# Moving the start of attention, the x tiles and the order of the projections in a hybrid decoder layer

**Trace summary.** One profiled execution on the slowest core, in us unless ns is written; L12 is line 12 of the kernel. 1 busy time (PEld: TensorE's weight loads), 2 busy tenths in 40 slices (PEclk: granted clock), 3 DMA queues, 4 the chain that ended last, 5 costly groups with the idle time before them and its releaser, 6 DMA issues.

```text
span 2441.4 us, 34075 instructions; the slowest of 8 cores (2411.5 to 2441.4 us)
## 1 busy us (share of the span) xinstructions
PE 1544.0 (63%) x9472; PEld 741.7 (30%) x9640; DVE 1127.1 (46%) x2164; ACT 1084.3 (44%) x1557; POOL 677.1 (28%) x535
## 2 busy tenths in 40 slices
PE   1588277742867529764546677875588836963883
PEld 1234133331433314332222333332233313421431
DVE  4234334452425525454124666543565426824753
ACT  0023146431655417753545687863689601500330
POOL 1100156343543325222001422112211033304323
PEclk9776589866878759996558898997899968986887
DMA  7441246213432345313100465442122352423332
GB/s 199 108 71 27 78 107 132 68 55 118 89 88 45 86 137 130 87 50 94 71 3 11 91 134 118 117 126 115 52 75 82 109 184 70 143 78 146 104 105 86
DMA packets 128346, 231.20 MB, mean 95 GB/s; under 512 B 25427, under 2 KB 35460, under 8 KB 126118
## 3 DMA queue, kind: packets, MB, share of 16 engines
q1 hardware_dynamic: 108886, 191.91, 25.3%
q0 software_dynamic: 19280, 37.10, 9.8%
HBM read 233.91 MB, written 32.15 MB: 109 GB/s over the span
## 4 chain that ended last, share of the span: by engine, by line
PE 36%; DVE 19%; issue 12%; DMA 12%; POOL 10%; ACT 9%; DVEq 1%; SPq 1%; ACTq 0%; POOLq 0%; another core or an unknown queue 0%
PE PP L726 26%; PE PP L730 7%; POOL ARENA L1854 6%; DMA ARENA<-xt 5%; DVE ARENA L1343 4%; DVE ARENA L1340 4%; DVE ARENA L1337 3%; DVE OACC L1340 3%; PE PP L798 2%; ACT ES L1152 2%; ACT ARENA L1152 2%; ACT WT L1152 2%; POOL ARENA L1915 2%; ACT SP L1152 2%; DMA VA<-w_ada 2%
## 5 line engine op out<-in xcount | busy, mean ns | idle before, releaser
L726 PE MATMUL PP<-ARENA 128*128 128x512 bf16 (+4 forms) x4306 | 973.4, 376 | 295.9 <-POOL ARENA L1898 129.0
L1854 POOL TENSOR_TENSOR ARENA<-ARENA 128x512 f32<-128x512 f32 (+2 forms) x286 | 443.3, 1554 | 1134.5 <-ACT ARENA L1152 302.2
L726 PEld LDWEIGHTS PP<-ARENA 128*128 128x128 bf16 (+3 forms) x4408 | 415.9, 102 | 814.7 <-issue 475.3
L1152 ACT ACTIVATE ES<-PP 128x1024 f32<-128x1024 f32 (+3 forms) x320 | 285.3, 892 | 401.2 <-PE PP L730 225.0
L1152 ACT ACTIVATE WT<-PP 128x1024 bf16<-128x1024 f32 (+3 forms) x320 | 285.4, 892 | 62.5 <-PE PP L730 60.8
L1152 ACT ACTIVATE SP<-ES 128x1024 bf16<-128x1024 f32 (+3 forms) x320 | 296.6, 927 | 0.1
L1152 ACT ACTIVATE ARENA<-ARENA 128x512 f32<-128x512 f32 (+1 forms) x330 | 207.7, 629 | 150.2 <-DVE ARENA L1340 126.4
L730 PE MATMUL PP<-SP,CBF 128*128 128x512 bf16 (+3 forms) x894 | 244.9, 383 | 14.4 <-ACT SP L1152 8.4
L726 PE MATMUL PP<-QT,KT 64*128 64x512 bf16 (+3 forms) x640 | 126.7, 383 | 172.0 <-ACT WT L1152 170.1
L1152 ACT ACTIVATE ARENA<-PP 128x512 f32<-128x512 f32 (+4 forms) x129 | 56.4, 465 | 309.5 <-PE PP L726 237.7
L798 PE MATMUL PP<-VA,WT 128*128 128x65 bf16 x2176 | 131.1, 203 | 28.8 <-DVE OACC L1340 28.4
(11 more groups left out here) (99 smaller groups left out, 1318.7 us busy)
## 6 DMA issues: line engine op xcount, KB each, us to landing
ARENA<-wd_s SPq DMA_DIRECT2D x132, 256.0 KB, 3.0
ARENA<-xt SPq DMA_DIRECT2D x96, 256.0 KB, 2.7
ARENA<-wg_s SPq DMA_DIRECT2D x66, 256.0 KB, 2.7
ARENA<-wu_s SPq DMA_DIRECT2D x66, 256.0 KB, 2.7
ARENA<-w_ada SPq DMA_DIRECT2D x64, 256.0 KB, 3.0
ARENA<-wfm POOLq DMA_DIRECT2D x48, 256.0 KB, 5.0
ARENA<-wtm POOLq DMA_DIRECT2D x12, 1024.0 KB, 8.7
ARENA<-w_down SPq DMA_DIRECT2D x44, 256.0 KB, 3.1
```

Of the source, the lines that this page charges most:

```text
L726: return e.matmul(out, lhsT=lhsT, rhs=rhs, start=start, stop=stop)
L1152: return e.activation(out=out, in_=in_, func=func, bias=bias, scale=scale)
L1854: return e.tensor_tensor(out=out, in0=in0, in1=in1, op=op)
```

**Old kernel.**

| | before |
|---|---|
| time, median of 3 runs | 2436.21 us (2434.97 to 2440.07) |
| time of the profiled execution | 2443.07 us |
| its span, slowest core (6) | 2441.4 us (cores 2411.5 to 2441.4) |
| TensorE matmul busy | 1544.0 us (63%) |
| VectorE busy | 1127.1 us (46%) |
| ScalarE busy | 1084.3 us (44%) |
| GpSimd busy | 677.1 us (28%) |
| HBM traffic over the span | 109 GB/s |
| mean granted TensorE clock, core 6 | 0.809 |

**Task.**

```python
def reference(x, c, w_ada, b_ada, w_in, gla_w_gate, gla_b_gate, sb_norm_g, gla_norm_g, w_out, ...):
    c_act = jax.nn.silu(c)                       # BATCH 4, SEQ 4096, D_MODEL 1024, DEPTH 1
    mod = c_act @ w_ada[l] + b_ada[l]
    shift_a, scale_a, gate_a, shift_f, scale_f, gate_f = jnp.split(mod[:, None, :], N_MOD, axis=-1)
    h = x * (1.0 + scale_a) + shift_a
    y = hybrid_mixer(h, w_in[l], ...)
    x = layer_norm(DEEPNORM_ALPHA * x + (1.0 + gate_a) * y, ln1_g[l], ln1_b[l])
    h = x * (1.0 + scale_f) + shift_f
    y = conv_glu_ffn(h, w_ff_gate[l], w_ff_up[l], conv_w[l], conv_b[l], w_down[l])
    return layer_norm(DEEPNORM_ALPHA * x + (1.0 + gate_f) * y, ln2_g[l], ln2_b[l])

def hybrid_mixer(h, w_in, ...):
    proj = h @ w_in
    sb_q, sb_k, sb_v, g_q, g_k, g_v, g_lr, g_r = jnp.split(proj, split_at, axis=-1)
    # stick-breaking attention, 8 heads x 64: w_ts = beta_ts * prod_{s<j<t}(1 - beta_tj), beta = sigmoid(q.k/8)
    o_sb = stick_breaking_attention(heads(sb_q, 8), heads(sb_k, 8), heads(sb_v, 8))
    o_sb = head_rms_norm(o_sb.transpose(0, 2, 1, 3)).reshape(B, S, SB_WIDTH) * sb_norm_g
    log_a = jax.nn.log_sigmoid(g_lr @ gla_w_gate + gla_b_gate) / GLA_GATE_TEMP
    # gated linear attention, 4 heads, key 64, value 128, chunks of 64, state carried from chunk to chunk
    o_gla = gla_chunked(heads(g_q, 4), heads(g_k, 4), heads(g_v, 4), heads(log_a, 4))
    o_gla = head_rms_norm(o_gla.transpose(0, 2, 1, 3)).reshape(B, S, GLA_V_WIDTH) * gla_norm_g
    o_gla = o_gla * jax.nn.silu(g_r)
    return jnp.concatenate([o_sb, o_gla], axis=-1) @ w_out
```

**Patch.**

- The plan starts attention behind 16 conversions, projection K0, four V blocks, eight more conversions and Q0. The rest of the first tile's projections go into the stream between units.
- Later tiles go in the order K, V (with the GLA steps left from the tile before), gates, Q, R (with the first 12 GLA slots). The conversions of the next tile are woven into Q and R.
- The last tile's remaining GLA slots stand beside the halo units.
- x tiles: 16 lie in space of K and V that isn't used yet, the next ones in nine slots, seven of which also lie there; the last eight tiles use two slots.
- The rows of `w_ada` for the first modulation come in eight loads of 1 MB from two queues. The other modulation sums (`mc`) move from GpSimd to VectorE. The swish products (`srm`) move from VectorE to GpSimd.
- The output weights and the first `xq` rows are loaded ahead of the switch to the second layout of the arena.

The core of the diff:

```diff
-FM_NAMES = ["LR", "GK0", "GK1", "GQ0", "GQ1", "Q0", "Q1", "Q2", "Q3", "K0", "K1", "K2", "K3"]
-FM_IX = {n: i for i, n in enumerate(FM_NAMES)}
-TM_NAMES = ["GV", "R", "V"]
+W_ORDER = ["LR", "GK0", "GK1", "GQ0", "GQ1", "Q0", "Q1", "Q2", "Q3", "K0", "K1", "K2", "K3"]
+W_IX = {n: i for i, n in enumerate(W_ORDER)}
+FM_FIRST = ["K0", "Q0", "K1", "Q1", "K2", "Q2", "K3", "Q3", "LR", "GK0", "GK1", "GQ0", "GQ1"]
+FM_LATER = ["K0", "K1", "K2", "K3", "LR", "GK0", "GK1", "GQ0", "GQ1", "Q0", "Q1", "Q2", "Q3"]
+FM_NAMES = {t: FM_LATER if t else FM_FIRST for t in range(4)}
+FM_IX = {(t, n): 13 * t + i for t in range(4) for i, n in enumerate(FM_NAMES[t])}
+TM_NAMES = ["V", "GV", "R"]
+TM_SRC = [2, 0, 1]
 
...
 NSTG = 2
-NXT = 2
+GLA_EARLY = 12
+NXT = 9
+NXT_OWN = 2
+XSLOT, XUSE, XPREV = {}, {}, {}
+_uses = {}
+for _i in range(16, 96):
+    _s = (_i - 16) % NXT if _i < 88 else (_i - 88) % NXT_OWN
+    XSLOT[_i], XUSE[_i] = _s, _uses.get(_s, (0, None))[0]
+    XPREV[_i] = _uses.get(_s, (0, None))[1]
+    _uses[_s] = (XUSE[_i] + 1, _i)
+XNEXT = {p: i for i, p in XPREV.items() if p is not None}
...
+def conversions(t):
+
+    return [("cv", 12 * t + i) for i in range(12)]
+
+
+def own_rows(t):
+
+    return [[("tm", t, "R", j), ("sr", 4 * t + j), ("srm", 4 * t + j)] for j in range(4)]
+
+
+def woven(main, extra):
+
+    out, k = [], 0
+    for i, g in enumerate(main):
+        g = list(g)
+        while k < len(extra) * (i + 1) // len(main):
+            g.append(extra[k])
+            k += 1
+        out.append(g)
     return out
 
 
-def macro_heavy(t):
-    return [("fm", t, f"K{h}", hf) for h in range(4) for hf in range(2)] + [("tm", t, "V", j) for j in range(8)]
+def first_tile():
+
+    cv = conversions(0)
+    head = cv[0:8] + [("cvh",), ("fm", 0, "K0", 0), ("fm", 0, "K0", 1)] + [("tm", 0, "V", j) for j in range(4)]
+    head += cv[8:12] + [("fm", 0, "Q0", 0), ("hfm", "Q0")]
+    rest = [[("tm", 0, "V", j)] for j in range(4, 8)]
+    for h in (1, 2, 3):
+        rest += [[("fm", 0, f"K{h}", 0)], [("fm", 0, f"K{h}", 1)], [("fm", 0, f"Q{h}", 0), ("hfm", f"Q{h}")]]
+    rest += [[("fm", 0, n, hf)] for n in ("LR", "GK0", "GK1") for hf in range(2)]
+    rest += [[("fm", 0, n, 0), ("hfm", n)] for n in ("GQ0", "GQ1")]
+    rest += [[("tm", 0, "GV", j)] for j in range(8)]
+    return head, rest
+
+
+def keys_values(t):
+
+    out = [[("fm", t, f"K{h}", hf)] for h in (0, 1, 2) for hf in range(2)]
+    out += [[("tm", t, "V", j)] for j in range(8)]
+    return out + [[("fm", t, "K3", hf)] for hf in range(2)]
+
+
+def gla_inputs(t):
+
+    out = [[("fm", t, n, hf)] for n in ("LR", "GK0", "GK1") for hf in range(2)]
+    return out + [[("tm", t, "GV", j)] for j in range(8)]
+
+
+def queries(t):
+
+    return [[("fm", t, f"Q{h}", 0)] for h in range(4)]
+
+
+def beside(main, slots, first=0):
+
+    out, k = [], 0
+    for i, g in enumerate(main):
+        want = len(slots) * max(0, i + 1 - first) // max(1, len(main) - first)
+        g = list(g)
+        while k < want:
+            g += slots[k]
+            k += 1
+        out.append(g)
+    return out
 
...
 def h_steps():
     out = []
     for u in range(17):
+        g = []
         if u < 16:
-            out += [("hz", u), ("he", u)]
+            g += [("hz", u), ("he", u)]
         if u > 0:
-            out.append(("hv", u - 1))
+            g.append(("hv", u - 1))
         if u < 16:
-            out += [("hn", u), ("hw", u)]
-    out += [("hF",), ("hR",), ("hM",), ("hQ",), ("hT",), ("hO", 0), ("hO", 1), ("hS",), ("hRR",), ("hN",), ("hX",)]
-    return out
+            g += [("hn", u), ("hw", u)]
+        out.append(g)
+    end = [("hF",), ("hR",), ("hM",), ("hQ",), ("hT",), ("hO", 0), ("hO", 1), ("hS",), ("hRR",), ("hN",), ("hX",)]
+    return out, end
 
...
+    head, rest = first_tile()
+    for s in head:
         pl.add(s, step_weight(s), step_jobs(s))
+    r_rows = own_rows(0) + [[("hr",), ("hsr",), ("hsrm",)]]
+    groups_p = rest
     gla = macro_gla(0)
-    hv = macro_heavy(0)
-    for i, s in enumerate(hv):
-        pl.add(s, step_weight(s), step_jobs(s))
-        for g in gla[i:i + 1]:
-            for s2 in g:
-                pl.add(s2, step_weight(s2), step_jobs(s2))
-    gla = gla[len(hv):]
-
-
-    stream = [list(g) for g in gla]
-    groups_p = []
+    groups_p += beside(woven(r_rows, conversions(1)[:8]), gla[:GLA_EARLY])
     for t in range(1, 4):
-        groups_p += [[s] for s in macro_head(t)]
-        hv, gl = macro_heavy(t), macro_gla(t)
-        n = max(len(hv), len(gl))
-        for i in range(n):
-            g = []
-            if i < len(hv):
-                g.append(hv[i])
-            if i < len(gl):
-                g += gl[i]
-            groups_p.append(g)
-
-    np_, qi = len(groups_p), 0
+        gi = gla_inputs(t)
+        groups_p += beside(woven(keys_values(t), conversions(t)[8:]), gla[GLA_EARLY:])
+        groups_p += gi + [[("fm", t, "GQ0", 0)], [("fm", t, "GQ1", 0)]]
+        gla = macro_gla(t)
+        main = queries(t) + own_rows(t)
+        groups_p += beside(woven(main, conversions(t + 1)[:8] if t < 3 else []), gla[:GLA_EARLY])
+    tail_gla = []
+    for g in gla[GLA_EARLY:]:
+        if tail_gla and tail_gla[-1][-1][0] in ("g1", "g3"):
+            tail_gla[-1] += g
+        else:
+            tail_gla.append(list(g))
+
+    np_, qi, late = len(groups_p), 0, []
+    stream = []
     for i, g in enumerate(groups_p):
-        want = min(NPREP, (i + 1) * NPREP // (np_ - 8) + 1)
-        held = any(s[0] in ("sr", "srm") or (s[0] == "tm" and s[2] == "R") for s in g)
-        while qi < want:
-            if held and qi in after:
-                break
+        g = late + list(g)
+        late = []
+        want = min(NPREP, i * NPREP // (np_ - 8))
+        while qi < want and not late:
             g.append(("pr", qi))
             if qi in after:
-                g.append(after[qi])
+                late.append(after[qi])
             qi += 1
-    assert qi == NPREP
-    stream += groups_p
+        stream.append(g)
+    assert qi == NPREP and not late
+    stream.append([("sw1",)])
+    hs, he_ = h_steps()
+    stream += [[s] for g in beside(hs, tail_gla) for s in g]
     stream.append([("sw",)])
-    hs = h_steps()
     ds = d_steps(0)
     stream.append([ds[0]])
-    stream += [[s] for s in hs]
+    stream += [[s] for s in he_]
     stream += [[s] for s in ds[1:]]
...
-                need.setdefault(("tm", u.t, "V", u.kb - 8 * u.t), n_)
-            need.setdefault(("fm", u.t, f"Q{u.hp}", 0), n_)
+        spare = 4 if u.t else 0
+        if u.kb >= 8 * u.t:
+            need.setdefault(("fm", u.t, f"K{u.hp}", (u.kb - 8 * u.t) // 4), n_ - 3 - spare)
+            need.setdefault(("tm", u.t, "V", u.kb - 8 * u.t), n_ - 1 - spare)
+        need.setdefault(("fm", u.t, f"Q{u.hp}", 0), n_ - 3 - spare)
...
     after_unit = {("dL", t): LAST_OF[4 * t + 3] + 4 for t in range(4)}
+    after_unit.update({("fm", t, "Q0", 0): U_FIRST[t - 1] for t in (2, 3)})
...
-    XT = [cv.take([P, 512], F32) for _ in range(NXT)]
+    XT = [cv.take([P, 512], F32) for _ in range(NXT_OWN)]
...
-    WAS = [x[:, c * 4096:(c + 1) * 4096].rearrange("p (k n) -> p k n", k=8) for x in (KTF, VAF) for c in range(2)]
-    EABF = EAB.rearrange("p a n -> p (a n)")
-    XHT = EABF[:, 0:256].rearrange("p (k n) -> p k n", k=8)
-    HTH = EABF[:, 256:384].bitcast(BF16).rearrange("p (k n) -> p k n", k=8)
-    SRH = OC[0:32, :, :].rearrange("p h d -> p (h d)")
+    WAS = [KTF[:, c * 2048:(c + 1) * 2048] for c in range(4)]
+    XV = [VAF[:, c * 2048:(c + 1) * 2048].rearrange("p (k n) -> p k n", k=4) for c in range(4)]
+    XT += [KTF[:, h * 2048 + 1536:(h + 1) * 2048] for h in range(4)]
+    XT += [VAF[:, 6240 + 512 * h:6752 + 512 * h] for h in range(3)]
+    XHT = OC.rearrange("p a n -> p (a n)")[:, 0:256].rearrange("p (k n) -> p k n", k=8)
+    HTH = VAS[:, 15552:15808].rearrange("p (k n) -> p k n", k=8)
+    SRH, OH = LRAB[96:128, 0:512], LRAB[96:98, 512:1024]
...
+        def mc(q):
+            kind, a, b = PREP[q]
+            st = STG[q % NSTG]
+            if kind != "mc":
+                return
+            e.wait_ge(ring("ld_st", q % NSTG), 16 * (q // NSTG + 1))
+            if b == 0:
+                if a > 4:
+                    is_full(("mg", a - 1))
+                vts(ACC, st, CACT[:, 0:1], None, ALU.mult).then_inc(sm["pd"], 1)
+                return
+            e.wait_ge(sm["pd"], PD_END[q] - 1)
+            vstt(ACC, st, CACT[:, b:b + 1], ACC, ALU.mult, ALU.add).then_inc(sm["pd"], 1)
...
+        def srm(i):
+            x = swish_ix(i)
+            e.wait_ge(sm["sr_a"], 3 * (x + 1))
+            ptt(SR[:, i % 4, :], SR[:, i % 4, :], EU, ALU.mult).then_inc(sm["sr_p"], 1)
+
+        def hsrm():
+            e.wait_ge(sm["sr_a"], 3 * (swish_ix(None) + 1))
+            e.drain()
+            ptt(SRH, SRH, EU[96:128, :], ALU.mult).then_inc(sm["sr_p"], 1)
+            e.wait_ge(sm["sr_p"], swish_ix(None) + 1)
...
+        for g in range(4):
```

(167 more changed lines are left out.)

119 lines of the change are left out of this document (57 added, 62 removed), and 2 rows, old and new, of the table sem_names.

**Forecast.** It took the kernel as bound by waits in fixed instruction orders, not by any engine. Terms 105 + 30 + 20 + 30 + 20 - 15 = 190 us gave 2246 us, range 2170 to 2335.

**After the run.** New time over old: 0.9554, so faster.

| | before | after |
|---|---|---|
| median time | 2438.14 us (2434.97 to 2504.61, 4 runs) | 2327.99 us (2323.76 to 2333.58, 4 runs) |
| span of the slowest core | 2441.4 us (core 6) | 2332.0 us (core 2) |
| TensorE / VectorE / ScalarE / GpSimd busy | 1544.0 / 1127.1 / 1084.3 / 677.1 us | 1572.6 / 1160.0 / 1084.5 / 521.7 us |

The ratio of after to before is 0.9554, 95% interval 0.9525 to 0.9582: about 109 us of 2436 are gone. GpSimd is busy 155 us less, since the modulation sums left it; TensorE and VectorE are busy 29 and 33 us more (core 2 against core 6). So what went is idle time. (Medians of some runs hold executions disturbed on one die; ratios leave these out.)

The account below looks back on a forecast made before the run.

Parts of the forecast that it names:

- The later x gaps: About 270 to 320, 563 to 612, 870 to 915 us: nine tiles ahead and spread conversions remove 105 of 145 us wait.
- The start: At the kernel's start: modulation (MODP) some 8 us earlier and 16 x tiles already landing, worth 30 us.
- Attention beside the first tile's projections: Head projections share time with attention; first exponential near 100 us, not 207.6; stream behind grows; overlap worth 20 us.
- GLA (the gated linear attention) beside matmul groups: GLA steps that stood alone (225 to 265 us) get matmul groups beside them: about 10 us a tile, 30 in all.
- beside the halo units: Halo stretch, 1180 to 1240 us, takes the last GLA in and finds its weights loaded: 20 us.
- Modulation sums from GpSimd to VectorE: 56 products of 1568 ns plus adds leave GpSimd for VectorE, which is 46% busy: counted 0 us.
- longer queues: Longer VectorE queues and denser DMA beside attention: 15 us back, against the gain.
- the strongest way to a loss: Stream forced between first attention units: TensorE waits 2 to 3 us more in some 80 groups; gain eaten, 2460 us.

**Why the prediction was right in kind and too large.**

The forecast was 2246 us (2170 to 2335), a gain of 190 us; 109 came. The main cause of the measured gain is what it named first: the waits for x tiles in front of the conversions (the steps that scale and shift x and write it as bf16) of tiles 1 to 3. Undoing just the nine slots and the woven conversions made the changed kernel 78 us slower (ratio 0.9875 where it had 0.9554), with 113 us of waits for x back on VectorE and GpSimd each. The other 31 us are shared out less surely.

Its terms one by one (a unit is one of the 320 pieces of attention; unit 32 is the first of tile 1; times at units are means of the cores):

- **The later x gaps, 105 us forecast.** 78 measured. The waits did go: 131 us of them on each of two engines in the kernel before, at most 0.8 us after. But not all of a wait is a gain: putting back 113 us of waiting cost 78 us.
- **The start, 30 us, for a modulation 8 us earlier and x tiles that are there by then.** The modulation is ready at 53.6 us, 3 us earlier than before (56.7): with `w_ada` loaded by rows, all sums end together, and 32 small f32 matmuls (6.96 us) stand behind the last one; before, 24 of the 32 ran while sums were still being made. The waits for x behind it (31 us on GpSimd) are gone. With all projections of the first tile ahead of attention again, unit 0 came at 134.4 us, for 194.0 in the kernel before, with 11 weights of stream fewer ahead of it (a weight is a projection of one 128 x 512 block); an estimate with the 2.2 us that a weight took there leaves some 35 us to the start. So the size is about right at unit 0, but no run undid the start alone, and how much of it reaches the end isn't shown.
- **Attention beside the first tile's projections, 20 us.** About 15: with all of these projections ahead of attention again, the kernel took 15 us more (ratio 0.9614, 0.9577 to 0.9652, against 0.9525 to 0.9582).
- **GLA (the gated linear attention) beside matmul groups, 30 us, and beside the halo units, 20 us** (halo: the 32 rows of the other core that the convolution needs). With the last tile's GLA ahead of the halo units the kernel took 13 us more, with an interval that holds zero, and its stretch from unit 128 to unit 176 took 12.7 us more. But that is against GLA alone in front, not against the kernel before: there the stretch took 328.8 us, and 330.6 after. So of these 20 us nothing is seen in the stretch. The 30 were not measured apart.
- **Modulation sums from GpSimd to VectorE, 0 us.** No run undid it. In the kernel before GpSimd waited 17.9 us for `w_ada` at these sums (core 6); after, VectorE waits 35.2 us for it (core 2), ahead of all that follows in its order. What that costs stays open.
- **Against it, 15 us for longer queues.** This is the step that failed. The prediction had named the place, the stream forced ahead of the first units of tile 1, as the strongest way to a loss, and its sum left it out.

What the front cost: attention starts 116 us earlier (78.3 us for 194.0), yet unit 32 came 21 us later than before (401.7 for 380.8). In between it paused for 170 us (on core 2 unit 26 begins at 170.9 us, unit 27 at 341.2), since 58 weights of stream stand there with no unit between them, at 3.7 us each where the first tile's projections took 2.2 in the kernel before. TensorE was busy for only 144 of the 217 us from unit 26 to unit 28 (170 to 387 us). One part of that has a name: weight preparation, spread over the stream by count of groups, was drawn into the pause, 58 of its 124 steps ahead of unit 32 where there had been 21. With it moved behind this stretch, the 217 us became 163 and unit 32 came 43 us earlier, yet the kernel was no faster (ratio 0.9580, 0.9553 to 0.9606).

So part of the pause is a price paid early: unit 32 stands 21 us later than in the kernel before, but with 14 more weights of stream and 37 more preparation steps done. An estimate of what that is worth: 8 more weights were done at unit 319, and the tail behind it was 15 us shorter (480.8 us for 495.6), so 14 weights are some 26 us. A preparation step was worth 0.8 us at unit 32 when they were moved, 1.7 at unit 64, so 37 are 31 to 62 us. By that the front gained 26 + 31 - 21 = 36 us to 67, where the forecast, with the start, the overlap, a third of the x gaps and of the GLA term, had 95. One more part of the pause is seen: a drain of GpSimd, new with the swish product that moved there, of 9.98 us on the chain of waits. What else made it slow (GLA steps behind each projection, loads of `w_ada` and `wtm`, the first conversions) no run took apart; it stays open.

Three terms were taken away one at a time, and cost 78, 15 and 13 us. That their sum is near 109 is no proof that nothing else counts: the parts of the x handling didn't add up among themselves, and the 13 us are not a gain over the kernel before. By the times of the units, the kernel before led by 21 us at unit 32 and the changed one by 84 at unit 128, a gain of 105 us, of which undoing the x handling gave back 67; 9 more us came up to unit 319 and 15 in the tail.

On the clock: in the stretch of 480 to 540 us the granted clock was 0.61 with blocked conversions and two slots and 0.85 in the changed kernel. In the kernel before, the first projection behind each block of conversions had waited 14.7, 25.5 and 23.05 us and ran its eight 512-column matmuls in 3.57, 3.44 and 3.57 us, 430 to 446 ns each, the lower of the two levels (1.2 GHz). The Trainium skill, "TensorE: Matmul & The Clock Gate", section "Wait — 56ns, not 53.3ns?", gives 426.7 ns for such a matmul on a cold array; the trace agrees. The same page of the Trainium skill, section "HAM oscillation — how this bites in real kernels", describes the pattern where the wait for a load makes the tile behind it start cold; the three blocks agree with it. And the Trainium skill, "DMA: Bandwidth & Descriptors", section "Rules for kernel authors", asks to issue a load early and wait for it late; the runs agree, with 62 us for the nine slots alone, 45 for the weaving alone and 78 for both.

**What to carry to other kernels.**

Two ways to hide a load, a deeper ring and other work between its uses, cover the same wait: each alone brought most of the gain (62 and 45 of 78 us), so when only one can be had, take it and don't price the second at its full value. Where the conversions really stood one by one between other work, behind unit 64, two slots were enough: the loss was 30 us there and 32 at the end. In a plan that all engines follow in order, an earlier start of one stream is worth only what the deadlines behind it leave: compare the time of a later milestone, with the work done by then, not that of the first instruction. And look at what a forced stretch pulls along: steps spread by count of groups pile up where groups are forced together.

**What the runs showed that wasn't expected.**

- In the first 60 us the loads of `w_ada` from two queues, with x behind them, moved 281 GB/s at a DMA share of 0.96, where the single queue had 202 at 0.78 (core 2 of both, before first). The pieces of `w_ada` also grew, from 512 columns of a row to 2048, so no run tells which of the three did it. Three us of it reached the modulation.

```profile
0.00:60.00 60.00, 7.34 (x32) 7.12 (x32) 24.79 (x38) 1.91 (x4) 8.74 (x17) 1.00 0.78 202
```

```profile
0.00:60.00 60.00, 8.91 (x37) 7.65 (x38) 27.43 (x44) 1.91 (x4) 12.00 (x22) 1.00 0.96 281
```

- The granted clock stayed low in the stretch of the halo units: TensorE ran 928 matmuls there, busy for 102 of 181 us, at a clock of 0.61. From 79 to 170 us, beside attention, it was busy for 78.5 of 91 us at 0.89.
